# A transformer decoder step on eight cores: turning row blocks by transposes, and adding a forget bias by one float32r product

## The chip, the cores and the metric

The kernel runs on all 8 NeuronCores of one Trainium2 chip. Each core has a TensorE (PE), a VectorE (DVE), a ScalarE (ACT), a GpSimd (POOL) and a SyncE (SP) that only issues DMAs here. The metric is the device time of the slowest core in microseconds (us), the median over several executions. All 8 cores run the same program on their own tokens and read the same weights from HBM; there is no communication between them.

## The reference, cut to what matters

One inference step of one layer: 256 prompt tokens and 8 sequences of 8 sampled tokens, model width 2048.

```python
mod = silu(c) @ w_ada + b_ada                 # shift, scale, gate, twice
u = x * (1 + scale1) + shift1
proj = u @ w_in                               # qa ka va f | qr kr vr gr | ga gb
# branch A, each of 8 heads: forgetting attention
s = q @ k.T / sqrt(d) + cq[:, None] - ck[None, :]    # c = running sum of log f
oa = softmax(where(causal, s, -inf)) @ v
# branch B: retention with rotary q, k and a decay per head, then group norm * silu(gr)
merged = sigmoid(ga) * (oa @ w_pa) + sigmoid(gb) * (ob @ w_pb)
x = LN(ALPHA * x + gate1 * (merged @ w_o))
a, b = split((x * (1 + scale2) + shift2) @ w_up)
x = LN(ALPHA * x + gate2 * ((gelu(causal_dwconv3(a)) * b) @ w_down))
```

All of it is float32. The term cq is the same for all keys of a query and falls out of the softmax, so the kernel adds only a bias for each key and head (`-ck`, "the forget bias").

## The kernel before, in words

**Tokens.** Each core holds T = 266 columns: 256 prompt tokens, 2 halo tokens and its 8 sampled tokens. Keys and values are computed for all 266, everything else only for its own R = 42 (32 prompt, 2 halo, 8 sampled).

**The weight stream.** All weights arrive as 696 chunks of 128x1024 float32 (512 KB), each by one DMA that SP issues in order (L488). There are 13 buffers `raw` (17 from the merge on). SP issues the DMA of a chunk when PE has used the chunk that held the buffer before (semaphore `used`). `UNITS` (`weave`, L69) lists the units in order: 24 groups `ada` of 8 chunks (the 12,288 columns of w_ada), for each of 8 heads four tiles `ka va kr vr` of 2 chunks, twelve row units `qr qa gr ga gb` of 8 chunks, then `pa pb o`, and 11 times `a b down`. `schedule` (L117) turns it into one list of entries that all engines walk: a chunk, and small jobs that are put behind later chunks (`at(n + 2, ...)`).

**Row units.** For ada, qr, qa, gr, ga, gb, pa, pb, a, b, o and down the weight chunk is the moving operand (512 columns), and the activations are the stationary one, with few columns: 64 for tokens, 32 for ada. Two (ada: four) blocks of the contraction run side by side in strips of the array, and each writes its own strip of PSUM partitions: partitions 0 to 41 and 64 to 105 of one bank hold two partial sums of the same 42 rows (ada: four strips with 2 rows each). ACT copies the bank to a `row_buf` (entry `rows_of`).

**The turn.** A row block has tokens on partitions and features on columns; the rest of the kernel wants features on partitions. Entry `turn` (`turn`, L1208) multiplies each of the four 128x128 blocks of `row_buf`, as the stationary operand, with a 0/1 matrix `sum_rows` (128x42; `pick`, 128x2, for ada; `sum_ext`, 128x44, for a). That turns the block and adds its strips in one product. The result stands in one of two `TURN` banks. Entry `use`, right behind it, has a consumer read it: DVE for ada, pa, pb, b, o_out and down_out, ACT for qr, qa, gr, ga, gb and a. ACT's `use` waits for `turned`, copies or exponentiates, waits for its own write and signals.

**Tile units.** For ka, va, kr, vr the weights are stationary and 266 token columns move, as float32r in three products of a rounded part and a rest (`w_hi` from ACT, `w_lo` from DVE, both at most 4 chunks ahead: `SPLITS`, `split`). One chunk is 24 such products.

**Head jobs.** Behind the tiles of each head come `rows`, `ret_scores`, `scores`, `ret_out`, `probs_t` and `attend`, spread over later chunks. `scores` (L1293) makes in `WORK_A` the 42x512 scores against 256 prompt keys and 256 cached keys, and adds the forget bias by a third product: an 8x42 matrix that has ones in row h (`head`) against `bias`, 8x512 float32. Ten new keys go the same way to `WORK_B`. `bias` is made once, in the entry `key_bias`, by an ACT copy from PSUM.

**The end.** The last unit of w_down ends with the four `down_out` groups, each turned and used, then a LayerNorm over features (`norm_shift`, `norm_part`, `norm_sum`, `norm_mean`, ...) and the output DMAs.

Of the kernel before, what the change touches and what calls it, by code (L numbers as in the profile page):

```python
# [209 lines left out]
SPLITS = [[m for m in range(AHEAD[n - 1] if n else LEAD, AHEAD[n]) if not WHOLE[m]] for n in range(CHUNKS)]  # L210
ROWS_NO = {e[1:]: k for k, e in enumerate(e for e in SCHEDULE if e[0] == "rows_of")}
# [32 lines left out]
def build(nc, a):  # L244
# [47 lines left out]
    pick = place("pick", [P, 2])  # L292
# [22 lines left out]
    bias = place("bias", [H, NK])  # L315
# [7 lines left out]
    sum_rows = place("sum_rows", [P, R])  # L323
# [57 lines left out]
    with ctx:  # L381
# [6 lines left out]
        def sem(name):  # L388
            return ctx.enter_context(nc.semaphore(name))
# [9 lines left out]
        c_exp_made, c_silu, c_made, ident_in, pick_made, bias_one = (  # L399
            sem(n) for n in ("c_exp_made", "c_silu", "c_made", "ident_in", "pick_made", "bias_one"))  # L400
# [18 lines left out]
        m_made, sum_rows_made, sum_ext_cleared, sum_ext_in = (  # L419
            sem(n) for n in ("m_made", "sum_rows_made", "sum_ext_cleared", "sum_ext_in"))  # L420
# [42 lines left out]
        def turned_cols(unit, width=R):  # L463
            return turned_bank(unit)[:, 0:GB * width].rearrange("p (k c) -> p k c", c=width)

# [48 lines left out]
        def _(pool):  # L514
# [13 lines left out]
            nc.gpsimd.memset(sum_ext[:], 0.0).then_inc(sum_ext_cleared, 1)  # L528
            for t, value in ((ones, 1.0), (mean, 1.0 / P), (ln_mean, 1.0 / D)):
                nc.gpsimd.memset(t[:], value).then_inc(ones_made, 1)  # L530
# [186 lines left out]
        def _(act):  # L717
# [14 lines left out]
            for e in SCHEDULE:  # L732
# [38 lines left out]
                elif what == "use":  # L771
                    kind, g, unit = e[1], e[2], e[1:]
                    heads = slice(4 * g, 4 * g + 4)
                    if kind in ("qr", "qa", "gr", "ga", "gb", "a"):
                        act.wait_ge(turned, TURN_NO[unit] + 1)
                    if kind == "qr":
                        if g:
                            act.wait_ge(q_roped, g)
                        src = turned_cols(unit)
                        copy(q_ret[:, heads, :], src)  # L780
                        copy(q_swap[0:64], src[64:P])
                        copy(q_swap[64:P], src[0:64]).then_inc(turn_is_read(unit), 1)
                        act.wait_ge(turn_is_read(unit), TURN_NO[unit] // 2 + 1)
                        act.sem_inc(q_made, 1)
                    elif kind == "qa":
                        copy(q_fox[:, heads, :], turned_cols(unit), DH ** -0.5).then_inc(turn_is_read(unit), 1)
                        act.wait_ge(turn_is_read(unit), TURN_NO[unit] // 2 + 1)
                        act.sem_inc(q_fox_made, 1)
                    elif kind == "gr":
                        copy(g_ret[:, heads, :], turned_cols(unit))  # L790
                        nc.scalar.activation(g_exp[:, heads, :], turned_cols(unit), ACT.Exp,
                                             scale=-1.0).then_inc(turn_is_read(unit), 1)
                        act.wait_ge(turn_is_read(unit), TURN_NO[unit] // 2 + 1)
                        act.sem_inc(g_exp_made, 1)
                    elif kind in ("ga", "gb"):
                        dst = sig_a if kind == "ga" else sig_b
                        nc.scalar.activation(dst[:, heads, :], turned_cols(unit), ACT.Exp,
                                             scale=-1.0).then_inc(turn_is_read(unit), 1)
                        act.wait_ge(turn_is_read(unit), TURN_NO[unit] // 2 + 1)
                        act.sem_inc(sig_exp, 1)  # L800
                    elif kind == "a":

                        q = g % 2
                        if g == 0:
                            act.wait_ge(cleared, 11)
# [21 lines left out]
                elif what == "key_bias":  # L827
                    is_a_written(act, "key_bias", 0)
                    copy(bias[:, 0:TP + PAST], WORK_A[0:H, 0:TP + PAST]).then_inc(a_taken, 1)
                    is_b_written(act, "key_bias", 0)  # L830
                    copy(bias[:, TP + PAST:NK], WORK_B[0:H, 0:NEW]).then_inc(b_taken, 1)
# [49 lines left out]
        def _(dve):  # L881
# [23 lines left out]
            dve.wait_ge(ident_in, 16)  # L905
            tt(pick[:], c_("ident", n=2), c_("ident", first=32, n=2), ALU.add).then_inc(pick_made, 1)
            for t in (2, 3):
                dve.wait_ge(pick_made, t - 1)
                tt(pick[:], pick[:], c_("ident", first=32 * t, n=2), ALU.add).then_inc(pick_made, 1)
            tt(sum_rows[:], c_("ident", n=R), c_("ident", first=HALF, n=R), ALU.add).then_inc(sum_rows_made, 1)  # L910

# [8 lines left out]
            for e in SCHEDULE:  # L920
# [4 lines left out]
                elif what == "use":  # L925
                    kind, g, unit = e[1], e[2], e[1:]
                    s = slice(4 * g, 4 * g + 4)
                    if kind in ("ada", "pa", "pb", "b", "o_out", "down_out"):
                        dve.wait_ge(turned, TURN_NO[unit] + 1)
                    if kind == "ada":  # L930
                        if g == 0:
                            dve.wait_ge(bias_one, 2)
                        tt(mod[:, s, :], turned_cols(unit, 2), spread(b_ada[:, s], 2), ALU.add
                           ).then_inc(turn_is_read(unit), 1)
                        dve.wait_ge(turn_is_read(unit), TURN_NO[unit] // 2 + 1)
                        dve.sem_inc(mod_made, 1)
                    elif kind in ("pa", "pb"):
                        dst = (sig_a if kind == "pa" else sig_b)[:, s, :]
                        dve.wait_ge(sig_made, 8)
                        tt(dst, turned_cols(unit), dst, ALU.mult).then_inc(turn_is_read(unit), 1)  # L940
                        if kind == "pb":
                            dve.wait_ge(turn_read[0], (TURN_NO[unit] + 2) // 2)
                            dve.wait_ge(turn_read[1], (TURN_NO[unit] + 1) // 2)
                            tt(by_block(merged[g], GB), sig_a[:, s, :], dst, ALU.add).then_inc(m_made, 1)
                    elif kind == "b":
# [4 lines left out]
                        tt(by_block(hidden[q], GB), conv[q][:], turned_cols(unit), ALU.mult  # L950
# [580 lines left out]
```

## Time and profile before

| | |
|---|---|
| median of 3 executions | 1192.24 us (1192.01 to 1213.03) |
| the profiled execution's own time | 1190.69 us |
| its span on the slowest core (2) | 1188.6 us |
| spans of the 8 cores | 1182.9 to 1188.6 us |
| PE, ACT, DVE, POOL busy | 82%, 15%, 13%, 12% of the span |
| DMA share of the queue that carries the weights | 95.5% |
| chain that ended last | DMA 56%, PE 42%, all else 2% |

Some 2.1 us of the profiled execution lie outside the span. A busy PE in this table is a union over overlapping records: products that are pipelined or side by side in the array count once. What one more or one less product costs is therefore read from the distance between the starts of two neighbours and not from the length of a record. A plain float32 product leaves two records of PE (and two weight loads).

### The profile page before, as it was taken

To read this page: it belongs to the slowest core of one execution; us is meant where nothing else is said; L and a number is where in the kernel's file an instruction comes from. 1 tells how busy PE (TensorE), PEld (TensorE's weight loads), DVE (VectorE), ACT (ScalarE), POOL (GpSimd) and SP (SyncE) were. 2 spreads that over 40 slices of the span, in tenths; PEclk is the share of its full clock that TensorE was granted. 3 is DMA by queue.
4 is the path that set the end of the run, shared out by engine and by line. 5 is a ranking of instruction groups with operands and counts; after the bars stand their busy time and mean duration, and the time that the engine had idled before them with its cause. 6 is when DMAs were issued, how large, how long until landed. Compare 5 with 4: busy or idle time off the path is not lost.

```text
span 1188.6 us, 12683 instructions; the slowest of 8 cores (1182.9 to 1188.6 us)
## 1 busy us (share of the span) xinstructions
PE 975.1 (82%) x5194; PEld 452.5 (38%) x5194; DVE 158.5 (13%) x306; ACT 179.0 (15%) x357; POOL 144.7 (12%) x284
## 2 busy tenths in 40 slices
PE   5568679999999999999998877776776777776776
PEld 0116155666667676757663212221111111111112
DVE  0001111222222232222221001100000000000003
ACT  0001112222222222223221001100000000000001
POOL 2111211110101010101023000210111001110110
PEclk9788989999999999999999999999999999999999
DMA  8999999999999999999999999999999999999993
GB/s 260 335 325 329 331 328 323 313 330 317 323 330 300 286 310 300 296 293 288 321 314 314 335 328 330 333 325 329 335 328 332 332 324 333 330 331 328 327 332 119
DMA packets 103018, 374.35 MB, mean 315 GB/s; under 512 B 11922, under 2 KB 12494, under 8 KB 102706
## 3 DMA queue, kind: packets, MB, share of 16 engines
q1 hardware_dynamic: 101330, 369.22, 95.5%
q0 software_dynamic: 1632, 4.34, 1.2%
q8 instruction: 41, 0.67, 0.2%
q14 instruction: 15, 0.12, 0.1%
HBM read 371.67 MB, written 1.84 MB: 314 GB/s over the span
## 4 chain that ended last, share of the span: by engine, by line
DMA 56%; PE 42%; SPq 1%; DVE 1%; ACT 0%; issue 0%; POOL 0%; POOLq 0%; ACTq 0%; DVEq 0%
DMA raw<-in_w 56%; PE bank L1115 41%; PE bank L1121 1%; DVE w_lo L883 0%; SPq L488 0%; PE bank L1320 0%; ACT w_hi L719 0%; SPq L501 0%; SPq L500 0%; DVE r L883 0%; ACT k_swap L719 0%; POOL r L547 0%; POOLq L381 0%; DVE rstd L883 0%; DVE mu_sq L883 0%
## 5 line engine op out<-in xcount | busy, mean ns | idle before, releaser
L1115 PE MATMUL bank<-raw,rows 128*64 128x512 f32 x1152 | 300.4, 618 | 86.6 <-DMA raw<-in_w 84.4
L1115 PE MATMUL bank<-raw,c_silu_of 128*32 128x512 f32 x768 | 160.5, 642 | 44.0 <-DMA raw<-in_w 36.8
L1115 PE MATMUL bank<-u_lo,w_hi 128*128 128x266 f32 x512 | 156.1, 305 | 15.0 <-DVE w_lo L883 15.0
L1115 PEld LDWEIGHTS bank<-raw,rows 128*64 128x64 f32 x1152 | 63.6, 136 | 269.3 <-DMA raw<-in_w 197.4
L1115 PE MATMUL bank<-u_hi,w_lo 128*128 128x266 f32 x512 | 150.5, 294 | 0.0
L1115 PE MATMUL bank<-u_hi,w_hi 128*128 128x266 f32 x512 | 150.4, 294 | 0.0
L719 ACT ACTIVATE row_buf<-bank 128x512 f32<-128x512 f32 x76 | 45.2, 595 | 517.3 <-PE bank L1115 517.3
L1115 PEld LDWEIGHTS bank<-u_lo,w_hi 128*128 128x128 f32 x512 | 100.7, 197 | 58.2 <-issue 51.2
L1115 PE MATMUL bank<-raw,hidden 128*64 128x512 f32 x352 | 93.5, 615 | 34.6 <-DMA raw<-in_w 34.0
L883 DVE TENSOR_TENSOR w_lo<-raw,w_hi 128x1024 fp32r<-128x1024 f32 x64 | 82.3, 1296 | 230.9 <-ACT w_hi L719 230.8
L1115 PEld LDWEIGHTS bank<-u_hi,w_hi 128*128 128x128 f32 x512 | 101.0, 197 | 0.0
L1115 PEld LDWEIGHTS bank<-u_hi,w_lo 128*128 128x128 f32 x512 | 100.9, 197 | 0.0
L719 ACT ACTIVATE w_hi<-raw 128x1024 fp32r<-128x1024 f32 x64 | 66.7, 1051 | 41.1 <-DMA raw<-in_w 41.0
L1115 PEld LDWEIGHTS bank<-raw,c_silu_of 128*32 128x32 f32 x768 | 25.8, 112 | 120.4 <-DMA raw<-in_w 77.6
L883 DVE TENSOR_TENSOR hidden<-conv,bank 128x168 f32<-128x168 f32 x11 | 3.6, 329 | 399.2 <-PE bank L1115 399.2
L1115 PEld LDWEIGHTS bank<-raw,hidden 128*64 128x64 f32 x352 | 18.3, 135 | 99.9 <-DMA raw<-in_w 80.9
L1115 PEld LDWEIGHTS bank<-sum_rows,row_buf 128*128 128x128 f32 x328 | 39.8, 191 | 25.7 <-issue 23.7
L699 POOL COPY a_ext<-s_conv 128x8 f32<-128x8 f32 x11 | 2.1, 191 | 355.4 <-ACTq L813 355.4
L1115 PE MATMUL bank<-raw,merged 128*64 128x512 f32 x128 | 34.5, 617 | 12.9 <-DMA raw<-in_w 12.7
L1115 PE MATMUL bank<-sum_rows,row_buf 128*128 128x42 f32 x328 | 44.1, 286 | 0.0
L619 POOL TENSOR_SCALAR probs<-probs,smx 42x522 f32<-42x522 f32 x8 | 13.0, 1625 | 205.9 <-DVE smx L1054 205.9
L1115 PEld LDWEIGHTS bank<-pick,row_buf 128*128 128x128 f32 x192 | 24.1, 197 | 14.3 <-issue 9.9
(225 smaller groups left out, 546.2 us busy)
## 6 DMA issues: line engine op xcount, KB each, us to landing
raw<-in_w SPq DMA_DIRECT2D x696, 512.0 KB, 18.6
x<-in_x SPq DMA_DIRECT2D x1, 2128.0 KB, 23.2
consts<-in_consts SPq DMA_DIRECT2D x1, 1106.5 KB, 22.4
state<-in_state POOLq DMA_DIRECT2D x1, 512.0 KB, 11.1
out_ret_prompt<-state_p POOLq DMA_DIRECT2D x8, 64.0 KB, 6.3
out_ret_sample<-state POOLq DMA_DIRECT2D x1, 512.0 KB, 9.2
few<-in_few SPq DMA_DIRECT2D x1, 427.2 KB
out_kv_new<-kv_own POOLq DMA_DIRECT2D x1, 336.0 KB, 8.0
```

What stands on the lines that cost most here:

```text
L619: nc.gpsimd.tensor_scalar(probs[:], probs[:], smx[:, 5:6], None, ALU.mult).then_inc(probs_made, 1)
L699: nc.gpsimd.tensor_copy(a_ext[q][:, :, QP:QP + 2], s_conv[:, k, :]).then_inc(hist, 1)
L719: return nc.scalar.activation(out, in_, ACT.Copy, scale=scale)
L883: return nc.vector.tensor_tensor(out, in0, in1, op)
L1115: return nc.tensor.matmul(out, lhsT, rhs, start=start, stop=stop, skip_group_check=True)
L1121: ins = nc.tensor.transpose(out[0:m, c * P:(c + 1) * P], src[:, c * P:c * P + m], c_("ident"))
```

## The change

1. `turn`: except for `a`, each of the four blocks is turned by a transpose with the 128x128 identity, and the bank then holds 4 x 128 columns: the turned block with its strips still apart. `sum_rows` and `pick` are gone.
2. The strips are added on DVE by one `tensor_reduce` for each unit: for ada into `mod`, followed by an add of `b_ada`; for all others into one of two SBUF buffers `added` (128x168). So DVE now has an instruction in `use` of qr, qa, gr, ga and gb, where it had none, and ACT waits for it before it reads `added`.
3. `scores`: the forget bias is added first, by one float32r product. `bias` becomes 64x512: rows 0 to 7 the rounded values (ACT), rows 32 to 39 the rest (DVE, new in `key_bias`). `heads`, 64x422, has the ones for both rows; its 128 columns from 42h on are the stationary operand. The ten new keys keep their float32 product.

```diff
@@ use, on ACT
-                    if kind in ("qr", "qa", "gr", "ga", "gb", "a"):
-                        act.wait_ge(turned, TURN_NO[unit] + 1)
+                    if kind in ("qr", "qa", "gr", "ga", "gb"):
+                        is_read(act, unit)
+                        src = added_of(unit)
...
-                        copy(q_fox[:, heads, :], turned_cols(unit), DH ** -0.5).then_inc(turn_is_read(unit), 1)
-                        act.wait_ge(turn_is_read(unit), TURN_NO[unit] // 2 + 1)
+                        copy(q_fox[:, four, :], src[:], DH ** -0.5).then_inc(free_of(unit), 1)
+                        is_free(act, unit)
...
@@ use, on DVE
-                    if kind in ("ada", "pa", "pb", "b", "o_out", "down_out"):
+                    if kind != "a":
                         dve.wait_ge(turned, TURN_NO[unit] + 1)
                     if kind == "ada":
...
-                        tt(mod[:, s, :], turned_cols(unit, 2), spread(b_ada[:, s], 2), ALU.add
-                           ).then_inc(turn_is_read(unit), 1)
-                        dve.wait_ge(turn_is_read(unit), TURN_NO[unit] // 2 + 1)
-                        dve.sem_inc(mod_made, 1)
+                        strips = turned_bank(unit)[:].rearrange("p (k t c) -> p k c t", k=GB, t=4)[:, :, 0:2, :]
+                        nc.vector.tensor_reduce(mod[:, s, :], strips, AX.X, ALU.add).then_inc(turn_is_read(unit), 1)
+                        is_read(dve, unit)
+                        tt(mod[:, s, :], mod[:, s, :], spread(b_ada[:, s], 2), ALU.add).then_inc(mod_made, 1)
+                    elif kind != "a":
+                        k = ADDED_NO[unit]
+                        if k >= 2:
+                            dve.wait_ge(free_of(unit), k // 2)
+                        halves = turned_bank(unit)[:].rearrange("p (k t c) -> p k c t", k=GB, t=2)[:, :, 0:R, :]
+                        both = added_of(unit)
+                        nc.vector.tensor_reduce(both[:], halves, AX.X, ALU.add).then_inc(turn_is_read(unit), 1)
+                        if kind in ("pa", "pb", "b", "o_out", "down_out"):
+                            is_read(dve, unit)
...
-                        tt(gated[n % 2][:], turned_cols(unit), gates[:, s, :], ALU.mult).then_inc(turn_is_read(unit), 1)
-                        dve.wait_ge(turn_is_read(unit), TURN_NO[unit] // 2 + 1)
+                        tt(gated[n % 2][:], both[:], gates[:, s, :], ALU.mult).then_inc(free_of(unit), 1)
+                        is_free(dve, unit)
@@ key_bias, on ACT and DVE
-                    copy(bias[:, 0:TP + PAST], WORK_A[0:H, 0:TP + PAST]).then_inc(a_taken, 1)
+                    act.wait_ge(heads_zero, 2)
+                    copy(bias[0:H, :], WORK_A[0:H, 0:TP + PAST]).then_inc(bias_hi_made, 1)
...
+                elif what == "key_bias":
+                    dve.wait_ge(few_in, 16)
+                    dve.wait_ge(heads_zero, 2)
+                    for first in (0, 32):
+                        nc.vector.tensor_copy(heads[first:first + H, 0:H * R], c_("head", H)).then_inc(heads_made, 1)
+                    dve.wait_ge(bias_hi_made, 1)
+                    tt(bias[32:32 + H, :], WORK_A[0:H, 0:TP + PAST], bias[0:H, :].bitcast(F32), ALU.subtract
+                       ).then_inc(a_taken, 1)
@@ turn, on PE
-                    for b in range(GB):
-                        ins = mm(TURN[n % 2][:, 2 * b:2 * b + 2], src[:, b * P:(b + 1) * P], pick[:], start=True, stop=True)
...
-                    ins = mm(TURN[n % 2][:, b * width:(b + 1) * width], src[:, b * P:(b + 1) * P], what[:],
-                             start=True, stop=True)
+                    block = src[:, b * P:(b + 1) * P]
+                    if kind == "a":
+                        ins = mm(TURN[n % 2][:, b * EXT:(b + 1) * EXT], block, sum_ext[:], start=True, stop=True)
+                    else:
+                        ins = nc.tensor.transpose(TURN[n % 2][:, b * P:(b + 1) * P], block, c_("ident"))
@@ scores, on PE
-                    mm(WORK_A[0:R, 0:TP], q, ka[:, 0:TP], start=True)
+                    if h == 0:
+                        pe.wait_ge(heads_made, 2)
+                    mm(WORK_A[:, 0:TP + PAST], heads[:, h * R:h * R + P], bias[:], start=True)
+                    mm(WORK_A[0:R, 0:TP], q, ka[:, 0:TP])
                     mm(WORK_A[0:R, TP:TP + PAST].rearrange("r (g s) -> r g s", g=NPG), q,
-                       k_past[:, :, h * PAGE:(h + 1) * PAGE])
-                    mm(WORK_A[0:R, :], head, bias[:, 0:TP + PAST], stop=True).then_inc(a_written, 1)
+                       k_past[:, :, h * PAGE:(h + 1) * PAGE], stop=True).then_inc(a_written, 1)
```

## Rows read from the trace of the kernel before

**Rows 1.** The page, core 2: the span in 40 equal slices
```profile
PE   5568679999999999999998877776776777776776
GB/s 260 335 325 329 331 328 323 313 330 317 323 330 300 286 310 300 296 293 288 321 314 314 335 328 330 333 325 329 335 328 332 332 324 333 330 331 328 327 332 119
```

**Rows 2.** Chain that ended last, in order of time: start us, us, what
```profile
123.66 45.23 DMA raw<-in_w x2
...
171.34 9.57 PE bank L1115 x60
...
621.51 12.89 PE bank L1115 x88
...
636.03 20.54 DMA raw<-in_w
```

**Rows 3.** Busy time by stretch: PE, PEld, DVE, ACT, POOL, PEclk, DMA share, GB/s
```profile
169.00:634.00 465.00, 457.90 (x2958) 295.22 (x2958) 117.65 (x205) 123.56 (x248) 62.98 (x85) 0.98 0.98 311
634.00:1150.00 516.00, 378.37 (x1578) 101.84 (x1574) 15.75 (x46) 31.52 (x74) 48.12 (x122) 0.99 1.00 329
```

**Rows 4.** By stretch, instructions of sum_rows alone (two rows), then of pick: PE, PEld, DVE
```profile
169.00:200.00 31.00, 2.07 (x16) 1.95 (x16) 0.00 (x0) 0.94 1.00 325
200.00:634.00 434.00, 12.83 (x96) 11.64 (x96) 0.00 (x0) 0.98 0.97 310
...
200.00:634.00 434.00, 13.38 (x104) 12.63 (x104) 0.00 (x0) 0.98 0.97 310
```

**Rows 5.** Timeline: a turn and the next product of PE, twice
```profile
403.79 1.09 PE L1115 MATMUL bank<-sum_rows,row_buf 128*128 128x42 f32 x8
404.81 1.91 PE L1115 MATMUL bank<-raw,c_silu_of 128*32 128x512 f32 x12
...
419.39 1.05 PE L1115 MATMUL bank<-pick,row_buf 128*128 128x2 f32 x8
420.38 2.79 PE L1115 MATMUL bank<-raw,rows 128*64 128x512 f32 x12
```

**Rows 6.** Timeline: six transposes of head jobs and the next product
```profile
385.88 0.55 PE L1121 MATMUL bank<-consts,va 128*128 128x128 f32 x3
386.26 0.49 PE L1121 MATMUL bank<-consts,kr 128*128 128x128 f32 x3
386.68 2.80 PE L1115 MATMUL bank<-raw,rows 128*64 128x512 f32 x12
```

**Rows 7.** Timeline: the bias product of scores and its neighbour; two float32r products
```profile
402.46 1.05 PE L1115 MATMUL bank<-bias,few 8*42 8x512 f32 x2
403.44 0.25 PE L1115 MATMUL bank<-ka,q_fox 128*42 128x10 f32 x2
...
407.00 0.28 PE L1115 MATMUL bank<-u_hi,w_lo 128*128 128x266 f32 x1
407.12 0.29 PE L1115 MATMUL bank<-u_lo,w_hi 128*128 128x266 f32 x1
```

**Rows 8.** Groups of DVE by shape: busy us, mean ns, idle before
```profile
L883 DVE TENSOR_TENSOR gated<-bank,gate 128x168 f32<-128x168 f32 x8 | 2.6, 331 | 49.1 <-PE bank L1115 49.1
L895 DVE TENSOR_REDUCE mu<-bank 128x42 f32<-128x168 f32 x2 | 0.7, 332 | 3.4 <-PE bank L1115 3.4
L1063 DVE COPY o_cen<-bank 128x336 f32<-128x336 f32 x1 | 0.5, 506 | 2.9 <-ACT o_sq L865 2.9
```

**Rows 9.** Timeline of the end: last turns, and DVE behind them
```profile
1176.42 1.98 PE L1115 MATMUL bank<-sum_rows,row_buf 128*128 128x42 f32 x16
...
1177.55 0.33 DVE L883 TENSOR_TENSOR gated<-bank,gate 128x168 f32<-128x168 f32 x1 [2.56 <-PE bank L1115]
...
1179.40 0.33 DVE L883 TENSOR_TENSOR r<-r,shift 128x168 f32<-128x168 f32 x1
```

**Rows 10.** Waits of PE, whole span: us in total, times, longest
```profile
PE bank L1115 <- DMA raw<-in_w: 178.2, 297, 6.8
PE bank L1115 <- DVE w_lo L883: 15.0, 6, 2.9
```

**Rows 11.** A stall of PE behind a split, with its cause on DVE
```profile
306.25 3.10 DVE L883 TENSOR_TENSOR w_lo<-raw,w_hi 128x1024 fp32r<-128x1024 f32 x2 [6.72 <-ACT w_hi L719]
307.81 0.36 PE L1115 MATMUL bank<-u_lo,w_hi 128*128 128x266 f32 x1 [2.05 <-DVE w_lo L883]
```

**Rows 12.** A stretch at the lower clock, and the products in it
```profile
461.00:462.00 1.00, 1.00 (x6) 0.35 (x4) 0.00 (x0) 0.00 (x0) 1.00 (x1) 0.50 1.07 356
...
459.17 4.49 PE L1115 MATMUL bank<-raw,rows 128*64 128x512 f32 x12
```

More of the change, by code:

```diff
@@ L210 @@
 SPLITS = [[m for m in range(AHEAD[n - 1] if n else LEAD, AHEAD[n]) if not WHOLE[m]] for n in range(CHUNKS)]
+ADDED_NO = {e[1:]: k for k, e in enumerate(e for e in SCHEDULE if e[0] == "use" and e[1] not in ("ada", "a"))}
 ROWS_NO = {e[1:]: k for k, e in enumerate(e for e in SCHEDULE if e[0] == "rows_of")}
@@ L291, in build @@
     c_silu_of = place("c_silu_of", [P, KD * 2 + 32])
-    pick = place("pick", [P, 2])
+    added = [place(f"added{q}", [P, GB, R]) for q in range(2)]
     mod = place("mod", [P, 6 * KD, 2])
@@ L314, in build @@
     smx = place("smx", [R, 8])
-    bias = place("bias", [H, NK])
+    bias = place("bias", [64, TP + PAST], F32R)
+    bias_new = place("bias_new", [H, NEW])
+    heads = place("heads", [64, (H - 1) * R + P], F32R)
     state = place("state", [P, H, DH])
@@ L418, in build @@
         sq_made, o_rstd, ob_step, ob_made = (sem(n) for n in ("sq_made", "o_rstd", "ob_step", "ob_made"))
[L419 to L420 removed]
+        m_made, sum_ext_cleared, sum_ext_in = (sem(n) for n in ("m_made", "sum_ext_cleared", "sum_ext_in"))
+        added_free = [sem("added_free0"), sem("added_free1")]
+        heads_zero, heads_made, bias_hi_made = sem("heads_zero"), sem("heads_made"), sem("bias_hi_made")
         expand_step, gate1_made, ln_factors, gate2_made = (
@@ L464, in turned_cols, with added_of, free_of, is_read @@
             return turned_bank(unit)[:, 0:GB * width].rearrange("p (k c) -> p k c", c=width)
+        def added_of(unit):
+            return added[ADDED_NO[unit] % 2]
+        def free_of(unit):
+            return added_free[ADDED_NO[unit] % 2]
+        def is_read(eng, unit):
+            eng.wait_ge(turn_is_read(unit), TURN_NO[unit] // 2 + 1)
+        def is_free(eng, unit):
+            eng.wait_ge(free_of(unit), ADDED_NO[unit] // 2 + 1)
         def chunk_used(eng, n):
@@ L528, in _ @@
             nc.gpsimd.memset(sum_ext[:], 0.0).then_inc(sum_ext_cleared, 1)
+            for t in (heads, bias):
+                nc.gpsimd.memset(t[:].bitcast(F32), 0.0).then_inc(heads_zero, 1)
             for t, value in ((ones, 1.0), (mean, 1.0 / P), (ln_mean, 1.0 / D)):
@@ L772, in _ @@
                     kind, g, unit = e[1], e[2], e[1:]
-                    heads = slice(4 * g, 4 * g + 4)
-                    if kind in ("qr", "qa", "gr", "ga", "gb", "a"):
-                        act.wait_ge(turned, TURN_NO[unit] + 1)
+                    four = slice(4 * g, 4 * g + 4)
+                    if kind in ("qr", "qa", "gr", "ga", "gb"):
+                        is_read(act, unit)
+                        src = added_of(unit)
                     if kind == "qr":
@@ L796, in _ @@
                         dst = sig_a if kind == "ga" else sig_b
-                        nc.scalar.activation(dst[:, heads, :], turned_cols(unit), ACT.Exp,
-                                             scale=-1.0).then_inc(turn_is_read(unit), 1)
-                        act.wait_ge(turn_is_read(unit), TURN_NO[unit] // 2 + 1)
+                        nc.scalar.activation(dst[:, four, :], src[:], ACT.Exp, scale=-1.0).then_inc(free_of(unit), 1)
+                        is_free(act, unit)
                         act.sem_inc(sig_exp, 1)
@@ L803, in _ @@
                         q = g % 2
+                        act.wait_ge(turned, TURN_NO[unit] + 1)
                         if g == 0:
@@ L904, in _ @@
                ).then_inc(c_made, 1)
[L905 to L910, printed above, removed]
             dve.wait_ge(small_in, 16)
@@ L1214, in turn @@
                 src = row_buf[ROWS_NO[unit] % 4]
-                if kind == "ada":
-                    pe.wait_ge(pick_made, 3)
-                    for b in range(GB):
-                        ins = mm(TURN[n % 2][:, 2 * b:2 * b + 2], src[:, b * P:(b + 1) * P], pick[:], start=True, stop=True)
-                    ins.then_inc(turned, 1)
-                    return
                 if kind == "a":
@@ L1224, in turn @@
                 else:
-                    pe.wait_ge(sum_rows_made, 1)
-                what = sum_ext if kind == "a" else sum_rows
-                width = EXT if kind == "a" else R
+                    pe.wait_ge(ident_in, 16)
                 for b in range(GB):
-                    ins = mm(TURN[n % 2][:, b * width:(b + 1) * width], src[:, b * P:(b + 1) * P], what[:],
-                             start=True, stop=True)
+                    block = src[:, b * P:(b + 1) * P]
[3 more added lines that the diff above has]
+                        ins = nc.tensor.transpose(TURN[n % 2][:, b * P:(b + 1) * P], block, c_("ident"))
                 ins.then_inc(turned, 1)
```

36 lines of the change are left out of this document (16 added, 20 removed).

## The prediction

> **What bounds the kernel now.** I read the slices first [rows 1]: PE is at nine tenths from slice 8 to 21 and between five and eight tenths elsewhere, while the DMA rate is near 330 GB/s everywhere except where PE is full, where it falls to 286 to 323. So there are two regimes. The chain of waits [rows 2] sets their borders: it runs through a DMA until 168.9 us, then over PE to 634.4 us, broken only by a few us of splits, and from 636 us on through DMAs again. The stretches [rows 3] give the size: from 169 to 634 us PE is busy 457.9 of 465 us and the weights arrive at 311 GB/s; from 634 to 1150 us PE is busy 73% and they arrive at 329. What PE saves outside 169 to 634 us is worth nothing, since it waits there for DMAs anyway [rows 10]. What it saves inside shortens the path one for one, until the DMAs set the pace there too. That ceiling is 465 x (1 - 311/329) = 25.4 us.
>
> **The turns.** In the PE-bound stretch the products with sum_rows leave 16 + 96 = 112 records and those with pick 104 [rows 4]; a turn is 4 products of two records, so these are 14 and 13 turns. A turn with sum_rows holds PE from 403.79 to 404.81 us, 1.02 us; one with pick, whose moving operand has only 2 columns, 419.39 to 420.38 us, 0.99 us [rows 5]. The column count hardly matters, the eight loads and passes do. A transpose leaves one record: the six of va and kr (four of 128x128, two with 10 stationary columns) hold PE from 385.88 to 386.68 us, 0.80 us, so 133 ns each at most on average, and the first three alone 127 ns each [rows 6]. Four full ones: 4 x 133 = 0.53 us. Saved: 14 x (1.02 - 0.53) + 13 x (0.99 - 0.53) = 6.9 + 6.0 = 12.9 us. Bounds: if each transpose cost as much as a two-record product (255 ns), nothing; if it cost 110 ns, 2.5 us more.
>
> The Trainium skill ("TensorE: Matmul & The Clock Gate", Part 4: PE-mode transpose) gives about 275 ns for a 128x128 transpose inside a kernel, most of it access latency. Taken as occupancy that would be 1.10 us a turn, and this term would be about -3 us instead of +12.9; the rows above, three transposes started within 0.38 us, speak for latency that neighbours hide.
>
> **The bias product.** Before, it holds PE from 402.46 to 403.44 us, 0.98 us, with two records [rows 7]. After it is one float32r product with 512 columns. The nearest row is the float32r product with 266 columns, whose neighbour starts 0.12 to 0.13 us later [rows 7]; by columns, 0.125 x 512/266 = 0.24 us. Saved: 0.74 us a head, 8 heads, all in the stretch: 5.9 us. Bounds: if 512 columns took two passes, 0.50 us less a head (1.9 us in all); no gain above 0.98 x 8 = 7.8 us. The 64 rows and the 128 stationary columns instead of 42 change only the load, which runs beside the product before it. Being first in the group rather than last moves nothing else; the wait for heads_made is met once, by copies made at key_bias.
>
> **What is added beside PE.** DVE gets 41 reductions of 336 elements. Nearest rows: a reduction of 168 elements from PSUM takes 332 ns and a copy of 336 from PSUM 506 ns [rows 8]; I take 0.50 us, 20 us in all on an engine busy 118 of 465 us in the stretch [rows 3]. The 24 ada reductions are shorter. None of it is on the path while PE is full: `turn` and `use` stand at n + 2, four or more chunks ahead of the next split that DVE and ACT owe, and from there PE has at least 4 us of chunks. For qr, qa, gr, ga and gb ACT now waits some 0.6 us longer (reduction and hand-over) before its copies, and queued behind them on ACT are tile copies and the next w_hi. I cost it at nothing; if that cover is gone, the price is 0.6 us for each of 12 units, 7 us. `key_bias` gains two copies and a subtraction, about 1 us once, six chunks ahead of the next job of WORK_A: nothing. Two POOL memsets at the start stand ahead of the gather of lf_past, which is needed 150 us later: nothing. The turned bank is free earlier for b, pa and pb, since the reduction does not wait for gelu: nothing waited there.
>
> **The tail.** Behind the last chunk the turns of groups 2 and 3 start at 1176.42 us, DVE starts on group 2 at 1177.55 and ends its last subtraction at 1179.73 us [rows 9]. After: turned at 1176.95, DVE from 1177.07 us; each group now takes reduction 0.55, product, gated sum and subtraction at 0.36 each (0.33 and a hand-over), 1.6 us, so two end at 1180.3: 0.5 us later. The 24 earlier turns and reductions from 634 us on lie beside DMAs.
>
> **The sum.** 12.9 + 5.9 - 0.5 = 18.3 us off the profiled execution's 1190.69 us gives 1172.4. The median of the runs shown stands 1.55 us above that execution, so I forecast 1192.2 - 18.3 = 1174 us, a gain of 1.5%. It is 7 us below the DMA ceiling of 25.4, so the ceiling should not bind as a whole. Up to 300 us it is close, for heads 1 and 2 carry four row units each, but by then PE runs behind landed chunks in 13 buffers and can eat from them; if it could not, 2 to 3 us are lost.
>
> **Rivals.**
> *The DMAs do not speed up.* Their share is already 0.98 in the stretch, at only 311 GB/s [rows 3]. If a packet's time stays what it is there, only the idle 2% can be used: 9.3 us, less the tail: 1183 us; at worst nothing, 1193. Against it: PE never waits for a DMA between 200 and 600 us, and slices directly before and behind give 330 to 335 [rows 1]; a queue with few requests open can look busy. Chance 0.15.
> *A new wait on VectorE.* ACT's w_hi comes late behind the reduction, and PE waits for w_lo as at 307.8 us, where it lost 2.05 us [rows 11]. For it: such waits exist, 15.0 us in 6 [rows 10]. Against: those are behind kr's three copies, not behind a `use`. Gain 18.3 - 7 = 11: 1181 us. Chance 0.12.
> *The transposes save nothing*, being no cheaper than the products. Gain 5.9 - 0.5: 1187 us. Against it: rows 6. Chance 0.07.
> *The lower clock goes away.* At 461 us PE stands at 0.50 of its clock, the lower of its levels (1.2 GHz), after a score job and a turn with 2 moving columns; the 12 records behind it take 4.49 us against 2.79 us at 2.4 GHz [rows 12, 5]: 1.7 us. If shorter scores and 128 moving columns avoid one or two of these and a transpose costs 110 ns, the gain is 18.3 + 3.4 + 2.5 = 24.2, just under the ceiling: 1168 us. Chance 0.07.
> *The other side: the clock falls behind the turns.* If transposes do not keep PE's clock up and each of the 27 turns in the stretch is followed by a fall of 1.7 us, it loses 46 us against 18.3: 1220 us; it decides from 11 falls on (18.3/1.7). For it: the fall at 460 us came right behind a turn. Against: behind the six transposes at 386 us the 12 records take 2.80 us, the full clock, and a turn becomes shorter. Chance 0.04. The Trainium skill (the same page and section) says that transposes do not count as activity for the full clock; by that rule this rival is the outcome, and only the falls after the turns would show it.
>
> **How the numbers follow.** The forecast has 0.55, for 1169 to 1179 us (bounds of the bias term and of one transpose, 2 to 3 us of early starving). The likeliest is 1174. To hold 8 in 10, the range takes in the clock gain and the ceiling at the low end (1192 - 25.4 = 1167, less 2 us for how the median falls: 1165) and at the high end the DVE, the 1183 us and the no-saving cases: 1188. A change under 2% (24 us) is what a measurement of this kernel can hardly tell from none. Faster by over 2%, under 1168.4 us: half of the clock-gain case, the low edge of the forecast: 0.08. Slower by over 2%, above 1216: the falling clock, 0.03. Within 2%: 0.89.
>
> **What would show it.** In the changed profile: PE-bound chain from 169 us that ends near 615 us; DMA at 323 GB/s in it; four records a turn and 0.5 us to the next product; 8 bias records of one pass, 0.24 us to the next; reductions near 0.5 us; waits for w_lo still near 15 us; the span's end 0.5 us later behind the last chunk. It is wrong if PE shows new waits for DMAs inside the stretch, if waits for w_lo grow by over 3 us, or if the granted clock there leaves 0.98.

## The result: 16 us faster, and the profile after

The changed kernel takes 1176.89 us (median of 20 executions), the kernel before 1192.98 us beside it (20 executions). The ratio is 0.9868, with a 95% interval of 0.9853 to 0.9883: 15.7 us, 1.3% faster. Forecast were 18.3 us and 1174 us, with a range of 1165 to 1188. Executions in which one die runs disturbed are left out of every ratio here.

The slices of the page of the changed kernel (slowest core: 1, span 1173.1 us), to be laid beside [rows 1]:

```profile
PE   5567779999999999999997667777777767776775
GB/s 251 334 319 331 326 328 323 329 323 331 325 320 337 328 324 327 316 321 299 325 323 318 329 333 325 328 327 325 335 323 324 339 323 325 331 332 329 323 332 121
```

PE is still full over the same units, slices 7 to 21, but the rate of the weights no longer sinks to 286 there (its lowest is 299). By stretch (columns as in [rows 3]; core 2, the core of the rows of before, with the border of 634 us moved by 19 us and the last one by 16):

```profile
169.00:615.00 446.00, 435.80 (x2832) 278.59 (x2834) 126.61 (x235) 126.36 (x248) 60.23 (x85) 0.99 0.99 322
615.00:1134.00 519.00, 375.71 (x1506) 89.02 (x1500) 27.29 (x70) 32.14 (x75) 48.81 (x123) 0.99 1.00 329
```

The weights arrive at 322 GB/s in the stretch, where they came at 311 before, and at 329 outside it, as before: the gain lies where it was forecast. The two parts of the change in the timeline of core 1, one score job with a turn of ada behind it, and one turn before a chunk of a row unit, to be laid beside [rows 5, 7]:

```profile
393.89 0.50 PE L1141 MATMUL bank<-bias,heads 64*128 64x512 f32 x1
394.33 0.63 PE L1141 MATMUL bank<-ka,q_fox 128*42 128x256 f32 x2
394.79 0.59 PE L1141 MATMUL bank<-k_past,q_fox 128*42 128x256 f32 x2
395.22 0.21 PE L1141 MATMUL bank<-ka,q_fox 128*42 128x10 f32 x2
395.37 0.24 PE L1141 MATMUL bank<-bias_new,few 8*42 8x10 f32 x2
395.54 0.66 PE L1250 MATMUL bank<-consts,row_buf 128*128 128x128 f32 x4
396.12 1.91 PE L1141 MATMUL bank<-raw,c_silu_of 128*32 128x512 f32 x12
...
410.72 0.66 PE L1250 MATMUL bank<-consts,row_buf 128*128 128x128 f32 x4
411.31 1.94 PE L1141 MATMUL bank<-raw,rows 128*64 128x512 f32 x8
```

A turn is now four records and holds PE for 0.58 us (395.54 to 396.12) or 0.59, where it held 1.02 or 0.99. The bias product is one record and holds 0.44 us (393.89 to 394.33) where two held 0.98. The whole job is 1.65 us; before it ran from 401.47 to 403.79 us, 2.32.

What was added beside PE (page and groups of DVE, columns as in [rows 8]; then the waits of PE on core 1, as in [rows 10], and last one more wait of PE in the kernel before, on core 2):

```profile
L953 DVE TENSOR_REDUCE added<-bank 128x168 f32<-128x336 f32 x41 | 20.8, 507 | 519.5 <-PE bank L1250 519.4
...
L944 DVE TENSOR_REDUCE mod<-bank 128x8 f32<-128x32 f32 x24 | 4.5, 186 | 119.8 <-PE bank L1250 119.8
```

```profile
PE bank L1141 <- DMA raw<-in_w: 200.3, 321, 8.5
PE bank L1141 <- DVE w_lo L900: 15.0, 6, 3.4
...
PE bank L1141 <- ACT vr L736: 1.2, 1, 1.2
```

```profile
PE bank L1115 <- ACT vr L719: 0.5, 1, 0.5
```

The 41 strip sums take 507 ns each, and PE waits for w_lo about as long as before: 15.0 us in 6 on this core, 16.1 us by the mean over the cores against 15.5. One wait grew: for `vr` of head 0, near 181 us, PE waits 1.2 us on every core where it waited 0.5. The first turn of qr stands right before it, and ACT's copy of `vr` is queued behind ACT's use of that turn, which now waits for the strip sum on VectorE. PE waits more for DMAs, 190.6 us by the mean over the cores against 174.7. None of these waits lies between 175 us and the last tile product, so they stand where PE's saved time is worth nothing.

Behind the last chunk (timeline of the end of core 1, beside [rows 9]):

```profile
1160.30 1.42 PE L1250 MATMUL bank<-consts,row_buf 128*128 128x128 f32 x8
...
1160.99 0.51 DVE L953 TENSOR_REDUCE added<-bank 128x168 f32<-128x336 f32 x1 [1.78 <-PE bank L1250]
...
1162.59 0.50 DVE L953 TENSOR_REDUCE added<-bank 128x168 f32<-128x336 f32 x1
1163.13 0.33 DVE L900 TENSOR_TENSOR gated<-added,gate 128x168 f32<-128x168 f32 x1
1163.49 0.33 DVE L984 SCALAR_TENSOR_TENSOR r<-x,gated 128x168 f32<-128x168 f32 x1
1163.93 0.33 DVE L900 TENSOR_TENSOR r<-r,shift 128x168 f32<-128x168 f32 x1
...
1164.32 0.55 PE L1141 MATMUL bank<-r,ln_mean 128*128 128x168 f32 x2 [0.66 <-DVE r L900]
```

From the start of the last two turns to the end of DVE's last subtraction are 3.96 us (1160.30 to 1164.26) against 3.31 before, and PE now waits 0.66 us for DVE: VectorE is the path there.

### The profile page after: what moved, and what is told of

It reads as the page before. It is cut to its first block, busy times and chain, and to the rows that moved or that the text cites. A ratio compares the mean times of both kernels' runs of the same rounds, so it can differ in the third digit from the quotient of the medians.

```text
span 1173.1 us, 12231 instructions; the slowest of 8 cores (1164.9 to 1173.1 us)
## 1 busy us (share of the span) xinstructions
PE 943.9 (80%) x4926; PEld 413.2 (35%) x4926; DVE 183.6 (16%) x370; ACT 181.9 (16%) x357; POOL 144.6 (12%) x286
## 4 chain that ended last, share of the span: by engine, by line
DMA 58%; PE 39%; DVE 1%; SPq 1%; ACT 1%; issue 0%; POOL 0%; POOLq 0%; DVEq 0%; ACTq 0%
DMA raw<-in_w 58%; PE bank L1141 36%; PE bank L1250 1%; PE bank L1147 1%; SPq L503 1%; DVE w_lo L900 0%; ACT w_hi L736 0%; PE bank L1342 0%; DVE r L900 0%; DVE added L953 0%; ACT k_swap L736 0%; POOL r L564 0%; POOLq L383 0%; ACT q_swap L736 0%; DVE gated L900 0%
## 5 line engine op out<-in xcount | busy, mean ns | idle before, releaser
L953 DVE TENSOR_REDUCE added<-bank 128x168 f32<-128x336 f32 x41 | 20.8, 507 | 519.5 <-PE bank L1250 519.4
L1141 PEld LDWEIGHTS bank<-raw,hidden 128*64 128x64 f32 x352 | 18.3, 136 | 108.2 <-DMA raw<-in_w 91.8
L1250 PE MATMUL bank<-consts,row_buf 128*128 128x128 f32 x260 | 42.2, 285 | 1.5 <-ACT row_buf L736 1.4
L1250 PEld LDWEIGHTS bank<-consts,row_buf 128*128 128x128 f32 x260 | 28.0, 141 | 39.5 <-issue 33.6
L579 POOL TENSOR_SCALAR x<-x,mod 128x258 f32<-128x258 f32 (+1 forms) x32 | 14.0, 456 | 83.0 <-DVE mod L900 83.0
## 6 DMA issues: line engine op xcount, KB each, us to landing
state<-in_state POOLq DMA_DIRECT2D x1, 512.0 KB, 11.5
```

Of the source, the lines that this page charges most:

```text
L579: nc.gpsimd.tensor_scalar(x[:, k, s:t], x[:, k, s:t], mod[:, KD + k, col:col + 1], mod[:, k, col:col + 1], ALU.mult, ALU.add).then_inc(u_f ...
L953: nc.vector.tensor_reduce(both[:], halves, AX.X, ALU.add).then_inc(turn_is_read(unit), 1)
L1141: return nc.tensor.matmul(out, lhsT, rhs, start=start, stop=stop, skip_group_check=True)
L1250: ins = nc.tensor.transpose(TURN[n % 2][:, b * P:(b + 1) * P], block, c_("ident"))
```

## One thing was not in the sum: the clock

PE's granted clock in the two halves of the stretch, core 2: the kernel before, then the changed kernel.

```profile
170.00:400.00 230.00, 223.90 (x1440) 146.26 (x1441) 54.41 (x94) 61.72 (x123) 27.14 (x42) 0.98 0.98 317
400.00:600.00 200.00, 200.00 (x1295) 130.16 (x1294) 54.80 (x93) 53.33 (x107) 28.52 (x32) 0.98 0.96 300
```

```profile
170.00:400.00 230.00, 219.83 (x1417) 140.06 (x1417) 60.13 (x116) 65.46 (x124) 25.25 (x42) 0.99 1.00 326
400.00:600.00 200.00, 200.00 (x1318) 131.99 (x1316) 60.25 (x105) 55.41 (x112) 30.01 (x36) 1.00 0.98 319
```

0.98 of 200 us are two falls to half the clock, at 460 and 518 us, each as in [rows 12]; the changed kernel has none from 400 us on, with PE full in both. Over all cores and 180 to 604 us, in steps of 2 us, PE lost 5.8 us of work a core to the lower clock before (sum of one minus the granted share, times 2 us; 3.4 to 6.8) and 1.5 us after (0 to 1.7). The experiments had to tell whether that was chance.

## Experiments

They ran in three groups (names in x, y and z), each group on a chip of its own, and each ratio is to the kernel before beside it. In all three groups that kernel takes 1181 to 1182 us, 11 to 12 us less than in the first measurement. In the diffs the line `-` is the changed kernel unless said otherwise.

**The changed kernel again**, no edit.

> The changed kernel once more, beside its parts on the same chip. All theories: 15 to 17 us faster than the kernel before (ratio 0.987).

Ratio 0.9845 (0.9830 to 0.9861), 18.3 us, a little more than the 15 to 17 expected; repeated with a later group (z1_again below) 0.9859 (0.9844 to 0.9874), 16.7 us.

**The turns alone.** Bias, score job and key_bias as before the change:

```diff
-                    mm(WORK_A[:, 0:TP + PAST], heads[:, h * R:h * R + P], bias[:], start=True)
-                    mm(WORK_A[0:R, 0:TP], q, ka[:, 0:TP])
+                    mm(WORK_A[0:R, 0:TP], q, ka[:, 0:TP], start=True)
...
+                    mm(WORK_A[0:R, :], head, bias[:, 0:TP + PAST], stop=True).then_inc(a_written, 1)
```

> The turns and the strip sums of the change, with the forget bias as before it. Theory A (PE's occupancy in the PE-bound stretch decides): 27 turns there, each 0.40 to 0.44 us shorter by the changed kernel's trace, give 11.4 us, less 0.6 us behind the last chunk: 10.8 us faster, ratio 0.991. Rival B (fewer falls of PE's clock carry part of the gain): more than that or less, by 1.7 us for each fall that this half alone avoids. Rival C (VectorE's sums put ACT late): below 8 us.

Ratio 0.9879 (0.9863 to 0.9895): 14.3 us faster, 3.5 more than occupancy gives. Rival C falls.

**The bias product alone.** Turns, `use` and `sum_rows` as before the change, scores and key_bias as after (the diff is the other half of the change).

> The float32r bias product alone, turns as before the change. Theory A: a scores job is 0.67 us shorter in the changed kernel's trace (2.32 to 1.65 us), 8 heads: 5.4 us faster, ratio 0.9955, no loss at the end. Rival B: up to 3.4 us more, if the shorter score job avoids the two falls of the clock behind score jobs and turns (460 and 517 us).

Ratio 0.9938 (0.9925 to 0.9951): 7.3 us, 1.9 more than occupancy gives. The two halves make 21.6 us apart and 18.3 together. Each figure has an interval of some 2 us to either side, so the difference of 3 us alone shows little; that the halves share a gain of clock is read from the traces below.

**The sums four times.**

```diff
+                        if kind in ("qr", "qa", "gr", "ga", "gb"):
+                            for _again in range(3):
+                                nc.vector.tensor_reduce(both[:], halves, AX.X, ALU.add).then_inc(extra, 1)
+                                extras.append(0)
+                                dve.wait_ge(extra, len(extras))
                         nc.vector.tensor_reduce(both[:], halves, AX.X, ALU.add).then_inc(turn_is_read(unit), 1)
```

> The changed kernel with each strip sum of qr, qa, gr, ga and gb made four times one after the other (the first three are overwritten by the same numbers): ACT's use and all behind it on ACT and VectorE come 1.7 us later, 12 times, all inside the PE-bound stretch. Theory A (the sums are hidden): same time as the changed kernel, within 1 us. Rival C (each microsecond that ACT waits behind a sum delays a split): 12 x 1.7 = 20 us slower, all of the gain gone; waits of PE for w_lo would show it.

Ratio 0.9865 (0.9849 to 0.9881), some 2 us behind the changed kernel beside it, whose interval it overlaps; within 1 us was expected. The timeline shows the four sums of one unit, each after the other, ahead of ACT's read, and the waits of PE:

```profile
400.20 1.59 DVE L956 TENSOR_REDUCE added<-bank 128x168 f32<-128x336 f32 x3
401.83 0.51 DVE L959 TENSOR_REDUCE added<-bank 128x168 f32<-128x336 f32 x1
```

```profile
PE bank L1147 <- DVE w_lo L901: 16.2, 6, 3.3
...
PE bank L1147 <- ACT vr L737: 2.8, 1, 2.8
```

The three sums more take 1.6 us, and qr, qa, gr, ga and gb are 14 units (the text before and the expectation say twelve), so ACT is put off by some 22 us in all. That cost 2, of which 1.6 us lie at one place, `vr` of head 0 (2.8 us against 1.2), and some of the rest is clock: right behind that wait, near 180 us, six of the eight cores have a fall, and a core loses 2.3 us to the lower clock against 1.3. At `vr` the delay counts one for one, so there the single sum of the changed kernel is on PE's path too; elsewhere in the stretch it is hidden. Rival C falls.

**The turns twice, inside the stretch and outside.**

```diff
-                for b in range(GB):
+                inside = kind in ("qr", "qa", "gr", "ga", "gb") or (kind == "ada" and 9 <= unit[1] <= 20)
+                for b in [*range(GB)] * (2 if inside else 1):
```

(outside: `2 if not inside and kind not in ("a", "down_out") else 1`)

> The changed kernel with the four transposes of a turn made twice over, for the 24 turns that lie in the PE-bound stretch (qr, qa, gr, ga, gb, and ada 9 to 20). Theory A (each microsecond of PE there is on the path): 24 x 0.58 = 13.9 us slower than the changed kernel, ratio to the kernel before near 0.997. Rival E (the DMAs already set the pace of the changed kernel there): well under 7 us. Theory B on the clock: if transposes let the granted clock fall, twice as many bring falls in the stretch, 1.7 us each, and it is slower than the kernel before.

> The changed kernel with the four transposes of a turn made twice over, for the 35 turns outside the PE-bound stretch (ada 0 to 8 and 21 to 23, pa, pb, o_out, b; not those of down_out). Theory A: 35 x 0.58 = 20 us of PE's time more that lie beside DMAs: same time as the changed kernel, within 1.5 us, ratio near 0.985. If PE's time counts everywhere: 20 us slower.

Inside: ratio 0.9947 (0.9931 to 0.9963), 12.0 us behind the changed kernel of the group before (0.9845), 10.4 behind its repeat (0.9859); 13.9 was expected. Outside: 0.9854 (0.9839 to 0.9869), level with it, though 35 turns are doubled. The edit inside doubles 26 turns and not 24, since the row units are 14; 24 of them stand ahead of the last tile product. A turn of the first, twice over:

```profile
399.34 1.09 PE L1251 MATMUL bank<-consts,row_buf 128*128 128x128 f32 x8
400.36 1.91 PE L1141 MATMUL bank<-raw,c_silu_of 128*32 128x512 f32 x12
```

Eight transposes hold PE for 1.02 us, four for 0.58: the second four add 0.44, 111 ns each, and 0.14 us belong to entering and leaving. So 26 x 0.44 = 11.4 us were to be paid and 10.4 to 12.0 were; up to the last tile product 24 x 0.44 = 10.6, and that product starts 10.6 us later by the mean over the cores (595.1 us against 584.5). PE's time counts one for one inside and not at all outside.

**A product of the tiles left out.**

```diff
-                        mm(out, hi[:, w], u_hi[:, k, :])
-                        ins = mm(out, lo[:, w], u_hi[:, k, :], stop=k == KD - 1)
+                        ins = mm(out, hi[:, w], u_hi[:, k, :], stop=k == KD - 1)
```

> The changed kernel without the third product of the tile units (weight rest times rounded tokens): 512 products of 0.123 us, 63 us less for PE, so that the DMAs must set the pace all through; k, v of both branches lose that part of their precision. Theory A: the time falls to the ceiling, 25 us (2.1%) below the kernel before and no further, ratio near 0.979, with 328 GB/s in the former stretch. Rival E (the DMAs do not go faster there): ratio stays at 0.985 to 0.987.

Ratio 0.9793 (0.9778 to 0.9808): 24.4 us below the kernel before (22.7 to 26.2), for 63 us taken from PE on top of what the change saves. Its former stretch and the rest (columns as in [rows 3]):

```profile
169.00:560.00 391.00, 352.91 (x2151) 208.49 (x2152) 109.45 (x211) 114.88 (x222) 41.43 (x71) 0.97 1.00 331
560.00:1130.00 570.00, 424.71 (x1751) 110.16 (x1749) 39.71 (x97) 42.97 (x100) 56.46 (x136) 0.99 1.00 332
```

The DMAs go at 331 GB/s over the whole stretch as soon as PE lets them, and the time stops there: the ceiling of 25.4 us is real, and a DMA share of 0.98 at 311 GB/s in [rows 3] did not mean that the DMAs could do no more. The rival "the DMAs do not speed up" falls. PE is no longer full here: it waits 38 to 49 us a core for w_lo, and although the kernel has both halves of the change, a core loses 13.7 us to the lower clock between 180 and 604 us, with falls from 400 us on in seven of eight cores.

**The kernel before, profiled beside these runs.**

> The kernel before, one look at its trace on this chip, for PE's granted clock. Theory B: three to four falls of the clock a core between 200 and 604 us, among them ones near 460, 520 or 575 us that none of the profiles of the changed kernel or of either half has. If they are absent here, the falls of the first profile were chance and explain nothing.

It lost 6.0 us a core to the lower clock, 3.4 to 6.8. Seven of its cores have falls between 400 and 600 us, near 406, 460, 516 or 572 us, as seven of eight had in the first profile; the changed kernel (its first profile and the two later ones) has none there on any core, nor has either half alone, and their cores lose 1.1 us (turns), 1.9 us (bias) and 1.3 us (both) in all. It was not chance, and either half alone removes the late falls as long as PE is full. Core 2 of this run, then of the turns alone, then of the bias alone, 400 to 600 us:

```profile
400.00:600.00 200.00, 200.00 (x1295) 130.17 (x1293) 54.78 (x93) 53.38 (x106) 28.38 (x32) 0.98 0.93 300
```

```profile
400.00:600.00 200.00, 200.00 (x1302) 129.03 (x1298) 59.09 (x107) 55.22 (x111) 28.39 (x35) 1.00 0.97 314
```

```profile
400.00:600.00 200.00, 200.00 (x1341) 135.94 (x1340) 55.88 (x93) 54.34 (x108) 30.21 (x36) 1.00 0.97 311
```

**The changed kernel and the old turn at the end**, which avoids VectorE's sum where it is on the path:

```diff
-                        tt(gated[n % 2][:], both[:], gates[:, s, :], ALU.mult).then_inc(free_of(unit), 1)
+                        tt(gated[n % 2][:], turned_cols(unit), gates[:, s, :], ALU.mult).then_inc(turn_is_read(unit), 1)
...
+                    elif kind in ("o_out", "down_out"):
+                        ins = mm(TURN[n % 2][:, b * R:(b + 1) * R], block, sum_rows[:], start=True, stop=True)
```

> The changed kernel, as the yardstick for the next run on the same chip. Ratio 0.984 to 0.988.

> The changed kernel, but the eight turns of o_out and down_out are made as before the change: one product with sum_rows that adds the strips, read by VectorE straight from PSUM. Theory A (VectorE's sums are on the path only behind the last chunk, where they cost 0.6 us): 0.6 us faster than the changed kernel, too little for the ratio to show; the trace shows it: from the start of the last two turns to the end of the span 12.2 us as before the change, not 12.8. Rival: the pair of turns, 2 x 1.0 us again, costs PE more than VectorE gains, and nothing comes of it.

0.9844 (0.9828 to 0.9860) against 0.9859 (0.9844 to 0.9874) of the changed kernel beside it: the ratios do not tell them apart. The traces tell it: from the start of the last product with weights of w_down to the end of the span are 12.7 us on six of eight cores, and 13.3 or 13.4 us on six of eight with the changed kernel: 0.6 to 0.7 us. Its end:

```profile
1148.16 1.98 PE L1145 MATMUL bank<-sum_rows,row_buf 128*128 128x42 f32 x16
...
1149.28 0.33 DVE L902 TENSOR_TENSOR gated<-bank,gate 128x168 f32<-128x168 f32 x1 [2.68 <-PE bank L1145]
...
1151.13 0.33 DVE L902 TENSOR_TENSOR r<-r,shift 128x168 f32<-128x168 f32 x1
```

1148.16 to 1151.46 us is 3.30 us again, as before the change. The rival falls: PE has nothing else to do there.

**What keeps the clock up.** In the bias half, the product a second time (`-` is the bias half); in the turns half, the transposes a second time, by the edit shown above.

```diff
                     mm(WORK_A[:, 0:TP + PAST], head_ones[:, h * R:h * R + P], bias[:], start=True)
+                    mm(WORK_A[:, 0:TP + PAST], head_ones[:, h * R:h * R + P], bias[:], start=True)
```

> The kernel with the bias half alone and its float32r product made twice over (the second starts the group anew, so the scores are the same). The distance between the two gives the price of one: 0.22 to 0.24 us if it is one pass and the 0.44 us of the changed trace hold a changeover to the float32 product behind it, 0.44 us if the product itself takes that long. On the clock: the scores job is then about as long as before the change (2.1 to 2.3 us). If the falls near 460, 520 and 575 us return, it is the length of that quiet spell that brings them; if they stay away, it is the form of the product.

> The kernel with the turns half alone and the four transposes of the 24 turns in the PE-bound stretch made twice over: turns hold PE as long as before the change (1.02 us) and the scores job is as before it. If the falls near 460, 520 and 575 us return on most cores, the length of score job and turn together brings them and a transpose counts no more than a narrow product; if they stay away, 128 moving columns keep the clock up where 2 or 42 did not.

The bias product once (turns as before the change, core 2), and twice:

```profile
398.29 0.49 PE L1129 MATMUL bank<-bias,heads 64*128 64x512 f32 x1
398.71 0.63 PE L1129 MATMUL bank<-ka,q_fox 128*42 128x256 f32 x2
```

```profile
399.29 0.73 PE L1129 MATMUL bank<-bias,heads 64*128 64x512 f32 x2
399.95 0.63 PE L1129 MATMUL bank<-ka,q_fox 128*42 128x256 f32 x2
```

One holds PE for 0.42 us and two for 0.66: the product itself costs 0.24 us, and 0.18 us more are paid once beside its float32 neighbours. The score job is then some 1.9 us long and not 2.1 to 2.3 as expected, so this run tells little of the length of the spell; the next one does. On the clock, neither kernel has a single fall between 400 and 604 us on any core. Core 2 of the kernel with the transposes twice, and one of its score jobs with the turn behind it:

```profile
400.00:600.00 200.00, 200.00 (x1328) 133.06 (x1327) 59.57 (x103) 54.41 (x107) 30.04 (x36) 1.00 0.95 307
```

```profile
401.37 1.05 PE L1127 MATMUL bank<-bias,few 8*42 8x512 f32 x2
...
402.70 1.09 PE L1237 MATMUL bank<-consts,row_buf 128*128 128x128 f32 x8
403.72 1.91 PE L1127 MATMUL bank<-raw,c_silu_of 128*32 128x512 f32 x12
```

Here score job and turn are as long as before the change (the same 8-row bias product, 1.02 us of turn), and the falls stay away. So it is not the length of the spell but what PE does in it. What in the form decides these runs do not separate, and why either edit suffices stays open; the falls near 306 and 370 us, behind the waits for w_lo, come and go in all kernels.

## Why the prediction was right, and where it was not

**Where the time lies** held. Time is gained only between 169 and 634 us, and there one for one. Mean start over the cores of the last tile product: 606.8 us before, 587.3 after; in the later profiles (y4 and x1) 603.5 and 584.5.

**The turns** were mis-sized, by the term 4 x 133 = 0.53 us. They hold PE for 0.58: 14 x 0.44 + 13 x 0.41 = 11.5 us and not 12.9. The 133 ns were an average over six transposes in a row, two of them narrow; in a turn the 0.14 us of entering and leaving fall on four. The bound "no cheaper than a two-record product" was far off. The 275 ns of the Trainium skill ("TensorE: Matmul & The Clock Gate", Part 4: PE-mode transpose) agree with the length of a record here, 285 ns, but four records in a turn overlap: they hold PE for 0.58 us and not 1.10, and the cost is what the next start shows. The rival "the transposes save nothing" falls.

**The bias product** was mis-sized too. 0.24 us is what the product costs, as estimated from the 266-column one, but the job grew 0.67 us shorter and not 0.74, since a float32r product between float32 ones pays about 0.2 us once; the rest of the job gives 0.13 us of that back: 8 x 0.67 = 5.4 us and not 5.9.

**Beside PE** held in the main and missed one place. Waits for w_lo stayed near 15 us, a sum takes 507 ns where 500 were taken, and four sums in place of one cost 2 us in all. But the delay of ACT, which the forecast put at nothing, costs PE 0.7 us at `vr` of head 0 (0.5 to 1.2 us on every core). Of the rival "a new wait on VectorE" 0.7 us came true and not its 7 us (with all 14 units it would have been 8; the forecast counted 12). The forecast also read the weight rates where PE is full as 286 to 323 GB/s; two slices of [rows 1] show 330, which changes nothing in the sum.

**The tail** held in kind and was 0.6 to 0.7 us where 0.5 was said.

**The step that failed is the clock.** The forecast kept it at 0.98, gave the rival "the lower clock goes away" 0.07 and named 0.98 as a mark by which it could be wrong. The clock rose to 0.99 and 1.00. Of 5.8 us that a core lost, 4.3 came back (6.0 and 4.7 in the later profiles). By the forecast's own terms mended, 11.5 + 5.4 - 0.6 = 16.3 us; with the clock and less the 0.7 us at `vr`, 19.9 us, and 20.3 by the later profiles. Measured are 15.7 in the first group and 18.3 and 16.7 in the later ones, so some 2 to 4 us are missing.

Up to the last tile product the account closes. In the later profiles 24 turns stand ahead of it (13 x 0.44 + 11 x 0.41 = 10.2); with seven score jobs (4.7), 4.7 us of clock and 0.7 lost at `vr` they make 18.9, and 19.0 are read. For the turns alone it is 10.2 + 4.9 - 0.7 = 14.4 against 14.4, for the bias alone 4.7 + 4.0 = 8.7 against 8.1. In the first pair of profiles it is 18.5, and 19.5 are read, 1.4 of them already there when the stretch begins, at PE's last wait for w_lo before 178 us. Behind it that pair shows 17.6 us at the first chunk of w_down and 16.6 at its last: 2.9 us were given back between, where PE waits for DMAs, and the later pair gave nothing back (19.0, 19.2, 20.1). Whether that is the DMAs' own scatter between executions or follows from the change no run here settles. The total came out near the forecast by luck: two terms that were too large, one put at nothing and one that was missing offset each other.

**The falling clock** as the other side (1220 us, 27 falls of 1.7 us) is the opposite of what came: turning by transposes removed falls. The rule of the Trainium skill that it leaned on ("TensorE: Matmul & The Clock Gate", Part 4: PE-mode transpose), that a transpose does not count as activity for the full clock, would have each longer spell of transposes lower it; with eight transposes a turn no core had a fall between 400 and 604 us (granted clock 1.00), and with two-record products in their place it was 0.98 on core 2. The measurement decides: at the same length of turn they did better here than the narrow products that they replaced.

**The mark** "chain over PE ends near 615 us" was wrong as a mark: it ended at 602 us (core 1).

```profile
593.24 8.76 PE bank L1141 x51
...
602.34 13.27 DMA raw<-in_w
```

PE's first wait for a DMA behind the stretch came at 615.0 us by the mean over the cores, against 638.8 before, so the border moved by 24 us and more than the 19.5 gained. The reading is that behind the last head PE uses chunks faster than they arrive, and that with a smaller pile of landed chunks it meets the DMAs sooner than by the gain alone; no run tests it.

## What to carry to other kernels

Where a kernel has a stretch in which one engine is full and stretches in which DMAs set the pace, price a change by the stretch: the occupancy saved inside counts one for one up to the DMA ceiling (here 25 us), outside it is free to spend or to save. Take occupancy from the distance between starts, with the first and last instruction of the group counted, since entry and changeover cost as much as an instruction does (0.14 us a turn, 0.18 us for a float32r product among float32 ones). Add an operation on a second engine where the first one is full, after checking what the engines behind it owe the first at that point (0.7 us were lost at `vr`), and keep the old form at the end of the kernel, where the path runs through that second engine (0.6 us).

## What the runs showed of the hardware

- Four 128x128 float32 transposes behind one another hold PE for 0.58 us and eight for 1.02, 111 ns for each further one; products of the same 128 stationary columns with 2 or 42 moving ones hold it for 0.99 and 1.02 us for four, and each leaves two records.
- A float32r product with 512 moving columns costs 0.24 us behind another of its kind and 0.42 to 0.44 between float32 products.
- With PE busy all the time, its clock fell to half for 3.4 us, 1.7 us of work each, behind a float32 score job and a turn by narrow products: from 400 us on in 14 of 16 profiled cores of the kernel before. With a float32r bias product or transposes in the same spell, and even twice as many of either, none of 88 profiled cores had a fall from 400 to 604 us. In the run without a product of the tiles, where PE waits for w_lo, seven of eight cores had falls there again.
- A DMA share of 0.96 to 0.98 did not mean that the DMAs were at their limit: 300 to 311 GB/s at that share rose to 331, at a share of 1.00, once PE took its chunks sooner.
